# Norms of queries and keys by two rounded passes in place of one full-precision pass

## What was changed

VectorE gets a new helper, `sq_split`. It rounds the squares of a job to float32r (`sq_hi`) and takes the remainder (`sq_lo`, which lies where the squares lay). TensorE sums both in two float32r matmuls into the same bank, where it had one float32 matmul. `halves` becomes a float32r tile; its other user reads it as float32, as before. On VectorE `sq_split(n)` stands behind `w_rest(n + 2)` and ahead of `qk_scale(n - 1)`; for n = 7 it stands behind the evacuation of both gate jobs.

```diff
+        halves_r = rounded("halves_r", [P, P], "consts", 4 * P)
+        sq_hi = rounded("sq_hi", [P, 2, 512], "work", 2048)
+        sq_lo = rounded("sq_lo", [P, 2, 512], "work", 3072)
...
+            def sq_split(n):
+
+                dve.wait_ge(sq_ready, n + 1)
+                if n >= 2:
+                    dve.wait_ge(norm_done, n - 1)
+                v.tensor_copy(sq_hi[:, n % 2, :], sqb[:, n % 2, :]).then_inc(sq_hi_ready, 1)
+                dve.wait_ge(sq_hi_ready, n + 1)
+                v.tensor_tensor(sq_lo[:, n % 2, :], sqb[:, n % 2, :], sq_hi[:, n % 2, :].bitcast(F32),
+                                ALU.subtract).then_inc(sq_lo_ready, 1)
...
                     job_evac(("gate", 0, 1))
+                sq_split(n)
                 if n >= 1:
                     qk_scale(n - 1)
                 ada_quarter(GATE_A + n // 4, n % 4)
...
             def qk_norm(n):
-                pe.wait_ge(sq_ready, n + 1)
+                pe.wait_ge(sq_hi_ready, n + 1)
                 if n >= 2:
                     pe.wait_ge(rqk_ready, n - 1)
-                mm(banks[:, 2 + n % 2, :], halves, sqb[:, n % 2, :], start=True, stop=True).then_inc(norm_done, 1)
+                mm(banks[:, 2 + n % 2, :], halves_r[:], sq_hi[:, n % 2, :], start=True, stop=False)
+                pe.wait_ge(sq_lo_ready, n + 1)
+                mm(banks[:, 2 + n % 2, :], halves_r[:], sq_lo[:, n % 2, :], start=False, stop=True).then_inc(norm_done, 1)
```

More of the change, by code:

```diff
@@ L176, in hymba_block @@
         negones = rounded("negones", [P, P], "consts", 2 * P)
-        ident, ones, halves = (consts[:, n, :] for n in (0, 3, 4))
+        halves_r = rounded("halves_r", [P, P], "consts", 4 * P)
+        sq_hi = rounded("sq_hi", [P, 2, 512], "work", 2048)
+        sq_lo = rounded("sq_lo", [P, 2, 512], "work", 3072)
+        ident, ones = (consts[:, n, :] for n in (0, 3))
+        halves = halves_r[:].bitcast(F32)
         ident_bf, later_bf = (consts[:, 5, :].bitcast(BF16)[:, n * P:(n + 1) * P] for n in range(2))
@@ L284, in hymba_block @@
         qk_raw, sq_ready, norm_done, rqk_ready = sem("qk_raw"), sem("sq_ready"), sem("norm_done"), sem("rqk_ready")
-        qk_dve = sem("qk_dve")
+        qk_dve, sq_hi_ready, sq_lo_ready = sem("qk_dve"), sem("sq_hi_ready"), sem("sq_lo_ready")
         alibi_ready, lam_ready = sem("alibi_ready"), sem("lam_ready")
```

## The computation

```
def rms_norm(x, g):
    xf = x.astype(jnp.float32)
    y = xf * lax.rsqrt(jnp.mean(xf * xf, axis=-1, keepdims=True) + EPS)
    return (y * g.astype(jnp.float32)).astype(x.dtype)
...
        proj = h @ w_in[layer]
...
        dq = rms_norm(dq, q_norm_g[layer]) * qk_scale
        dk = rms_norm(dk, k_norm_g[layer])
...
        a_out = diff_attention(dq, dk, dv, lam)
...
    x = x + gt_f[:, None, :] * hier_moe(h, ...)
```

## The kernel as it stood

| | us |
|---|---|
| measured, median of 3 | 612.61 |
| profiled execution, its own time | 611.87 |
| its span | 609.9 |
| TensorE matmuls busy | 546.8 (90%) |
| VectorE busy | 297.9 (49%) |
| ScalarE busy | 184.2 (30%) |
| VectorE busy in the 38 us from 50 to 88 us | 28.37 |

### Profiler output for the unedited kernel

One profiled execution on the slowest core, in us unless ns is written; L12 is line 12 of the kernel. 1 busy time (PEld: TensorE's weight loads), 2 busy tenths in 40 slices (PEclk: granted clock), 3 DMA queues, 4 the chain that ended last, 5 costly groups with the idle time before them and its releaser, 6 DMA issues.

```text
span 609.9 us, 7759 instructions
## 1 busy us (share of the span) xinstructions
PE 546.8 (90%) x3018; PEld 344.5 (56%) x3018; DVE 297.9 (49%) x523; ACT 184.2 (30%) x328; POOL 78.8 (13%) x102
## 2 busy tenths in 40 slices
PE   1689999999998999999999948899999998898897
PEld 1577768778776666665445624444555544444443
DVE  4988774366888828563012485322332222223206
ACT  5265462244453357884134022000000000000002
POOL 8131100000000000000031202111122111110000
PEclk9989999999989999999999969999999999999999
DMA  8987856496253047000851199999999999999987
GB/s 334 401 251 268 319 177 234 136 400 224 68 174 138 2 154 328 1 1 1 352 215 53 58 403 324 423 411 421 419 421 420 419 418 420 418 420 420 420 356 288
DMA packets 43063, 169.36 MB, mean 278 GB/s; under 512 B 7896, under 2 KB 9944, under 8 KB 31124
## 3 DMA queue, kind: packets, MB, share of 16 engines
q1 hardware_dynamic: 32788, 140.81, 57.9%
q0 software_dynamic: 9104, 25.95, 12.0%
q10 hardware_dynamic: 1136, 2.11, 0.9%
HBM read 160.74 MB, written 16.25 MB: 290 GB/s over the span
## 4 chain that ended last, share of the span: by engine, by line
PE 69%; SPq 9%; DVE 8%; DMA 8%; ACT 3%; issue 2%; DVEq 0%; POOLq 0%; ACTq 0%
PE banks L1873 13%; PE banks L1741 9%; PE banks L1900 7%; DMA obuf<-in_w_dram 5%; PE banks L1576 4%; PE banks L1578 4%; PE banks L1577 4%; PE banks L1693 3%; DMA stage<-in_w_in_dram 3%; PE banks L1568 3%; PE banks L1677 3%; PE banks L1569 2%; PE banks L1570 2%; PE banks L1861 2%; SPq L458 2%
## 5 line engine op out<-in xcount | busy, mean ns | idle before, releaser
L888 ACT ACTIVATE work<-banks 128x256 f32<-128x256 f32 x16 | 6.1, 383 | 191.7 <-PE banks L1873 191.7
L1900 PE MATMUL banks<-stage,work 128*64 128x512 f32 x168 | 58.4, 598 | 4.8 <-ACT work L890 4.8
L1873 PE MATMUL banks<-qkT,work 128*64 128x256 f32 x272 | 61.3, 381 | 0.0
L1741 PE MATMUL banks<-stage,mixT 128*128 128x512 f32 x128 | 56.2, 594 | 0.0
L1385 DVE TENSOR_TENSOR work<-banks,gates 128x1024 f32<-128x1024 f32 x15 | 18.4, 1225 | 71.0 <-PE banks L1900 71.0
L1379 DVE TENSOR_TENSOR work<-work,banks 128x256 f32<-128x256 f32 x16 | 6.7, 421 | 82.5 <-ACT work L888 82.5
L1578 PE MATMUL banks<-hT_hi,w_lo 128*128 128x512 f32 x112 | 43.8, 391 | 0.0
L1873 PE MATMUL banks<-hT,work 128*64 128x256 f32 x192 | 42.9, 381 | 0.0
L928 DVE SCALAR_TENSOR_TENSOR mixT<-stage,small,mixT 128x1024 f32<-128x1024 f32 x32 | 41.0, 1282 | 0.6
L1576 PE MATMUL banks<-hT_hi,w_hi 128*128 128x512 f32 x96 | 40.4, 421 | 0.0
L1741 PEld LDWEIGHTS banks<-stage,mixT 128*128 128x128 f32 x128 | 24.0, 190 | 28.9 <-issue 28.9
(11 more groups left out here) (307 smaller groups left out, 1165.7 us busy)
## 6 DMA issues: line engine op xcount, KB each, us to landing
stage<-in_w_dram SPq DMA_DIRECT2D x30, 1024.0 KB, 8.8
qkT<-in_w_dram SPq DMA_DIRECT2D x22, 1024.0 KB
stage<-in_w_ada_dram POOLq DMA_DIRECT2D x16, 1024.0 KB, 5.8
hT<-in_w_dram SPq DMA_DIRECT2D x11, 1024.0 KB
stage<-in_w_in_dram SPq DMA_DIRECT2D x5, 2048.0 KB, 10.8
val<-in_w_dram SPq DMA_DIRECT2D x10, 1024.0 KB
mixT<-in_w_dram SPq DMA_DIRECT2D x10, 1024.0 KB
alibi<-in_w_dram SPq DMA_DIRECT2D x5, 1024.0 KB
```

Of the source, the lines that this page charges most:

```text
L1741: ins = mm(banks[:, w % 5, :], mixT[:, k, t * P:(t + 1) * P], wv[:, k % 4, half * 512:(half + 1) * 512], start=(k == 0), stop=(k == KD - 1))
L1873: ins = mm(banks[half * C:(half + 1) * C, 2, up * F:(up + 1) * F], heT[:, r, k * P + half * C:k * P + (half + 1) * C], w, start=(up + k == ...
L1900: ins = mm(banks[half * C:(half + 1) * C, 4 + 2 * r + col, :], geT[:, fc * P + half * C:fc * P + (half + 1) * C], w2s[2 * place + half][:, ...
```

## Timing with the edit

The kernel now needs 0.55% more time.

The changed kernel takes 615.22 us in the median of 7 runs, the kernel before 612.30 us in 7 runs of the same chip: ratio 1.0055, interval 1.0034 to 1.0077. One of the seven runs of before took 1413.42 us and is left out of the ratio, which therefore is not the quotient of the two medians (1.0048). The profiled execution took 615.89 us, the most of the seven. TensorE has less to do (544.9 us instead of 546.8), and the end is later.

The account below looks back on a forecast made before the run. TensorE's unbroken matmul chain, 50 to 112 us, was taken to bound; its 2.8 us saving is lost as the last split ends the last norm near 93.0 us, not 92.24: net about 0.7 us later, 613.1 us, range 611.0 to 615.0.

Parts of the forecast that it names:

- A norm gets 0.40 us cheaper on TensorE: Projection stage: two float32r matmuls take 0.46 us where the norm took 0.86 us; 2.8 us saved over seven norms.
- TensorE is busy without a break from 50 to 112 us, so what it saves should reach the end: Between 50 and 112 us the chain of waits runs along TensorE's matmuls, so savings or losses there reach the end.
- A split costs VectorE about 1.05 us, and the first norm loses 0.3 us: Per job, rounding about 0.4 us, remainder about 0.65 us; first split ends near 50.9 us, so that norm loses 0.3 us.
- VectorE's queue reaches the gates some 0.7 us earlier than before: At the gates: VectorE, pushed behind, recovers only about 0.3 us per period, so arrives 0.7 us earlier, not 2.8 us.
- A term that the sum put at nothing: the clock: Behind the last norm, ending near 93.0 us, the prediction counted no loss from TensorE's clock.
- The rival that priced the remainder at 0.98 us, so that VectorE's period passes TensorE's: Remainder costs as much as the activations' remainder, VectorE's period becomes the longer; end near 616 us, no separate chance given.

## Review

### Why the prediction was wrong

The forecast was 613.1 us, range 611.0 to 615.0; the kernel took 615.22 us. The direction was right, the size too small.

**The main cause.** The splits add 1.1 us per job to VectorE's fixed order, and VectorE comes late to the gates (the two `gate` jobs behind the eight), where TensorE needs both its last weight remainder and its last split. TensorE waits there 4.45 us, and its clock falls to half in the wait and stays there for about 7 us. This outweighs what the two rounded passes save: the scores, the next stage, begin 5.1 us later. With the splits taken away and both passes kept the kernel took 0.9961 of the time of before. With all splits kept on VectorE, but one load put back in its old order and the last norm moved behind the first `v` job (the next projection), it took 0.9999, against 1.0055 for the change; TensorE then waited 1.59 us, and the clock held.

**"A norm gets 0.40 us cheaper on TensorE": right.** ScalarE's squares, one per job, come 5.89 us apart in the middle, where the period was 6.34 us: 0.45 us per norm. ScalarE's timeline of the changed kernel:

```profile
62.89 0.60 ACT L721 ACTIVATE work<-banks 128x512 f32<-128x512 f32 x1 [2.61 <-PE banks L1595]
...
68.78 0.60 ACT L721 ACTIVATE work<-banks 128x512 f32<-128x512 f32 x1 [2.61 <-PE banks L1595]
```

**"TensorE is busy without a break from 50 to 112 us, so what it saves should reach the end": right, but for one stand.** It stood 0.46 us ahead of the second `gate` job. What it saves did reach the end where the splits were left out (0.9961).

**"A split costs VectorE about 1.05 us, and the first norm loses 0.3 us": right, and half right.** Rounding and remainder took 0.42 and 0.69 us. The matmul behind the first norm began 0.6 us later than before (51.46 against 50.86 us).

**"VectorE's queue reaches the gates some 0.7 us earlier than before": the step that failed.** It came 1.8 us later (89.26 against 87.50 us). The sum counted VectorE's own work and not the loads that VectorE itself sets off. The splits moved the use of each modulation quarter back, so the next quarter was issued at 64.18 us instead of 62.37, behind a 2 MB load at 62.9 us that it used to precede. It landed after 11.9 us instead of 5.9, and VectorE stood 3.78 us. With the old order of these two loads put back and nothing else, VectorE reached the same point at 86.80 us, the 0.7 us earlier of the forecast; with the quarters cut to an eighth of their columns, at 86.24 us. The work by itself was counted well.

**A term that the sum put at nothing: the clock.** The forecast let TensorE wait and then go on at full speed. This step failed too, and it failed also where the other one held. With the old load order put back, VectorE came to the gates as forecast and the norm ended near 93.1 us, where the forecast had 93.0; yet the clock was 0.59 from 92 to 96 us, the scores began 2.4 us later than before instead of 0.7, and the kernel took 1.0054 of the time of before. In the changed kernel the granted clock was 0.51 of full from 92 to 96 us and 0.64 from 96 to 100 us, that is 1.2 GHz for most of it. The last norm's two passes took 1.52 us instead of the 0.46 us of two full-speed passes, and the stretch from the first `v` matmul to the scores 1.5 us more than before. With constant matmuls in the wait the clock stayed at 1.00 and the scores began 2.0 us sooner, 0.2 us of it because the last norm began sooner; the ratio was 1.0040 (1.0020 to 1.0061), not clear of the change's.

**The rival that priced the remainder at 0.98 us, so that VectorE's period passes TensorE's: wrong in its mechanism.** Its 616 us came out near the measured time by luck: the remainder took 0.69 us, and VectorE's period was 5.50 us (a rounding at 54.06 us, the next at 59.56), under TensorE's 5.89.

**What stays open.** How the loss divides between the late load, the last split's place and the clock is not settled, since they act together. With the load order alone put back the kernel took 1.0054, with the last norm alone moved 1.0060, and only both together 0.9999; without late quarters it took 1.0036. After either move alone TensorE still waited, 2.2 and 3.7 us, and the clock still fell. Nor is it settled why the 5.1 us at the start of the scores were only about 3 us by the runs; a fall of the clock late in the profiled execution of before accounts for a part of that execution only.

### What to carry to other kernels

Work put on an engine that is half idle also delays what this engine releases: look up which loads wait for it, and what they will then queue behind. Before TensorE's work is traded for another engine's, find the place where TensorE next waits for that engine; here it was the end of the stage, where VectorE's queue had no slack, and not the middle, where it had 1.82 us per period. A wait of TensorE ahead of dense matmuls is to be priced with the clock behind it.

### What the runs showed of the hardware

A wait of TensorE after which the clock was low cost another 1.4 to 2.8 us behind it: the same work up to the scores took 24.3 to 25.2 us behind waits of 1.66 to 4.45 us, and 22.4 and 22.9 us where the clock held. Waits of 1.66, 2.2, 3.7 and 4.45 us, each with one of 0.87 us not long before it, were followed by a stretch with a granted clock between 0.50 and 0.66; one of 1.59 us, also with 0.87 us before it, was not, nor was one that constant matmuls had cut to 0.97 us. The Trainium skill, "TensorE: Matmul & The Clock Gate", section "What's actually happening", says that the throttled state is the default and that activity releases it; the traces agree in that the clock came back while TensorE worked: the projection matmuls of the changed kernel were 0.43 us apart behind the wait, and 0.23 us apart from 99.2 us on.

The order in which two engines issued their loads set how long the smaller one took, with no change to the bytes: the 1 MB quarter landed after 5.9 us when it went out 0.35 us ahead of the 2 MB load, after 11.9 us when it went out 1.3 us behind it, and after 5.2 us with the old order put back. The 2 MB load gained nothing by going first: it took 12.3, 16.0 and 12.6 us.
